# One token-block sum at the FFN entry: GpSimd in place of VectorE

**Profile.** How to read it: one execution, slowest core, us unless ns; L and a number is a source line. 1 busy time by engine, 2 the same in 40 slices (tenths; PEclk the granted TensorE clock), 3 DMA queues, 4 the chain that set the end, 5 groups by cost and what they waited for, 6 DMA issues and landing times.

```text
span 2797.4 us, 58520 instructions
## 1 busy us (share of the span) xinstructions
PE 2671.3 (95%) x23168; PEld 2421.9 (87%) x23168; DVE 1813.0 (65%) x2988; ACT 1342.4 (48%) x2520; POOL 142.0 (5%) x248
## 2 busy tenths in 40 slices
PE   7999998999999999899998999998989999999998
PEld 6998898999999878799997666666989999998777
DVE  4334328888888778633105777775259888887786
ACT  5363216555454434624225777775065554554343
POOL 0000000000000120000111000000000000000210
PEclk9999999999999999999999999999999999999999
DMA  4122212222222886322457777767122222226874
GB/s 151 59 69 70 80 51 73 84 70 77 80 72 76 295 280 202 111 87 90 135 151 237 248 248 242 242 222 253 48 80 70 84 69 77 83 70 200 286 246 139
DMA packets 244835, 385.06 MB, mean 138 GB/s; under 512 B 16200, under 2 KB 144734, under 8 KB 244652
## 3 DMA queue, kind: packets, MB, share of 16 engines
q1 hardware_dynamic: 209776, 283.10, 31.6%
q0 software_dynamic: 25536, 90.69, 9.3%
q10 hardware_dynamic: 9340, 8.66, 1.0%
HBM read 309.74 MB, written 72.64 MB: 137 GB/s over the span
## 4 chain that ended last, share of the span: by engine, by line
PE 76%; DVE 7%; DMA 6%; issue 5%; ACT 5%; SPq 0%; POOL 0%; ACTq 0%; DVEq 0%; POOLq 0%
PE ps L416 19%; PE ps L417 19%; PE ps L418 19%; PE ps L1394 2%; PE ps L1314 2%; PE ps L1386 2%; PE ps L1326 2%; PE ps L1412 2%; PE ps L1358 2%; DMA wd_s<-d_two 1%; DMA d_two<-wd_s 1%; PE ps L425 1%; PE ps L426 1%; DMA d_two<-in_w_down_dram 1%; PE ps L542 1%
## 5 line engine op out<-in xcount | busy, mean ns | idle before, releaser
L416 PE MATMUL ps<-w_hi,act_hi 128*128 128x256 f32 x1600 | 460.2, 288 | 6.1 <-ACT v_all L769 1.7
L418 PE MATMUL ps<-w_hi,act_lo 128*128 128x256 f32 x1600 | 453.3, 283 | 0.0
L417 PE MATMUL ps<-w_lo,act_hi 128*128 128x256 f32 x1600 | 453.2, 283 | 0.0
L416 PE MATMUL ps<-t_hi,wa_hi 128*128 128x272 f32 x1408 | 405.9, 288 | 2.1 <-DVE up_u L2119 1.3
L417 PE MATMUL ps<-t_lo,wa_hi 128*128 128x272 f32 x1408 | 405.6, 288 | 0.0
L418 PE MATMUL ps<-t_hi,wa_lo 128*128 128x272 f32 x1408 | 404.3, 287 | 0.0
L416 PEld LDWEIGHTS ps<-w_hi,act_hi 128*128 128x128 f32 x1600 | 304.6, 190 | 16.5 <-issue 9.7
L416 PE MATMUL ps<-b_hi,wa_hi 128*128 128x272 f32 x1056 | 306.8, 291 | 11.5 <-ACT b_sum L1965 7.5
L417 PE MATMUL ps<-b_lo,wa_hi 128*128 128x272 f32 x1056 | 306.3, 290 | 0.0
L417 PEld LDWEIGHTS ps<-w_lo,act_hi 128*128 128x128 f32 x1600 | 305.7, 191 | 0.0
L418 PEld LDWEIGHTS ps<-w_hi,act_lo 128*128 128x128 f32 x1600 | 305.3, 191 | 0.0
(11 more groups left out here) (365 smaller groups left out, 5372.8 us busy)
## 6 DMA issues: line engine op xcount, KB each, us to landing
pk_raw<-in_cache_sb_k_dram SPq DMA_DIRECT2D x128, 384.0 KB, 3.7
w_raw<-in_w_up_dram SPq DMA_DIRECT2D x88, 512.0 KB, 4.8
d_raw<-in_w_down_dram SPq DMA_DIRECT2D x154, 256.0 KB, 3.4
gated<-g_out POOLq DMA_DIRECT2D x44, 544.0 KB, 3.0
gt<-gated SPq DMA_DIRECT2D x44, 288.0 KB, 4.7
pv_hi<-in_cache_sb_v_dram SPq DMA_DIRECT2D x32, 384.0 KB, 4.1
pv_lo<-in_cache_sb_v_dram SPq DMA_DIRECT2D x32, 384.0 KB, 4.1
pv_raw<-in_cache_sb_v_dram SPq DMA_DIRECT2D x32, 384.0 KB, 4.7
```

What stands on the lines that cost most here:

```text
L416: pe.matmul(out, ahi, bhi, start=first, stop=False, **kw)
L417: pe.matmul(out, ahi, blo, start=False, stop=False, **kw)
L418: return pe.matmul(out, alo, bhi, start=False, stop=last, **kw)
```

**Old kernel.**

| | before |
|---|---|
| time, median of 3 runs | 2794.13 us (2787.39 to 2796.33) |
| profiled execution: time, span | 2799.0 us, 2797.4 us |
| TensorE busy | 2671.3 us, 95% |
| VectorE busy | 1813.0 us, 65% |
| ScalarE busy | 1342.4 us, 48% |
| GpSimd busy | 142.0 us, 5% (248 instructions) |
| chain that ended last | TensorE 76%, VectorE 7%, DMA 6%, issue 5%, ScalarE 5% |

**Reference program.**

```python
def conv_ffn(x, gain, w_up, cw, cb, w_down, past_rows):
    T = x.shape[1]
    up = rms_norm(x, gain) @ w_up            # (1088, 1024) @ (1024, 5632)
    ext = jnp.concatenate([past_rows, up], axis=1)
    conv = cb + sum(cw[j] * ext[:, j:j + T] for j in range(CONV_W))
    out = (jax.nn.silu(conv[..., :D_FF]) * conv[..., D_FF:]) @ w_down
    return out, ext[:, ext.shape[1] - (CONV_W - 1):]
```

**Patch.** GpSimd makes T3 in place of VectorE, behind a wait for the end of the turned tokens and for T1. T3 gets a semaphore of its own, `t3_ok`, and the counts that ScalarE waits for are renumbered. To free a semaphore, one scan in the attention of layer 1 signals `bs_scan` in place of `bs_edge`, with the waits renumbered.

```diff
@@ -360,7 +360,7 @@
 
         bs_k, bs_v = ([sem(f"bs_{n}{h}") for h in range(m)] for n, m in (("k", 2), ("v", 4)))
         st_ld, tl_out = sem("st_ld"), sem("tl_out")
-        bs_n, bs_edge, bs_b = sem("bs_n"), sem("bs_edge"), sem("bs_b")
+        bs_n, bs_b, t3_ok = sem("bs_n"), sem("bs_b"), sem("t3_ok")
         st_mm, st_ev, tl_ev = (sem(n) for n in ("st_mm", "st_ev", "tl_ev"))
         pad_ok, copied, y_out = sem("pad_ok"), sem("copied"), sem("y_out")
 
@@ -1581,11 +1581,11 @@
                 dve.wait_ge(bs_sig, 2 * G + 2)
                 if G % NGR == 0:
                     new = s_left[:, PAGES * P:PAGES * P + NQ]
-                    dve.tensor_tensor_scan(new[:, ::-1], new[:, ::-1], query_of[0:96, ::-1], 0.0, ALU.mult, ALU.add).then_inc(bs_edge, 1)
-                    dve.wait_ge(bs_edge, G // NGR + 1)
+                    dve.tensor_tensor_scan(new[:, ::-1], new[:, ::-1], query_of[0:96, ::-1], 0.0, ALU.mult, ALU.add).then_inc(bs_scan, 1)
+                    dve.wait_ge(bs_scan, G + G // NGR + 1)
                 dve.tensor_tensor_scan(c[:, ::-1], c[:, ::-1], zero1[0:96, 0:1].broadcast_to([96, 2 * P]),
                                        s_left[:, at + 2 * P:at + 2 * P + 1], ALU.mult, ALU.add).then_inc(bs_scan, 1)
-                dve.wait_ge(bs_scan, G + 1)
+                dve.wait_ge(bs_scan, G + G // NGR + 2)
                 dve.tensor_tensor(s, s, s_left[:, at + 1:at + 1 + w], ALU.mult).then_inc(bs_a, 1)
 
             def heads_out(b):
@@ -1972,14 +1972,17 @@
             if i == 0:
                 act.wait_ge(ft_ev, 24 * l + K0_DONE)
             elif i < 3:
-                act.wait_ge(t_add, 4 * l + i)
+                act.wait_ge(t_add, 3 * l + i)
             elif i == 3:
                 act.wait_ge(ft_ev, 24 * (l + 1))
-            elif i < 6:
-                act.wait_ge(t_add, 4 * l + i - 1)
+            elif i == 4:
+                act.wait_ge(t3_ok, l + 1)
+            elif i == 5:
+                act.wait_ge(t_add, 3 * l + 3)
             else:
                 act.wait_ge(t_lo, 7 * l + 4)
-                act.wait_ge(t_add, 4 * l + 4)
+                act.wait_ge(t_add, 3 * l + 3)
+                act.wait_ge(t3_ok, l + 1)
             act.activation(TB[i].hi[:, :, :], T_FROM[i][:, :, :], ACT.Copy).then_inc(t_hi, 1)
 
         def dve_t_lo(dve, l, i):
@@ -1995,9 +1998,10 @@
             dve.wait_ge(t_lo, 7 * l + 2)
             dve.tensor_tensor(t4.lo_f[:, :, :], b22.lo_f[:, :, :], t4.lo_f[:, :, :], ALU.subtract).then_inc(t_add, 1)
 
-        def dve_t3(dve, l):
-            dve.wait_ge(t_add, 4 * l + 1)
-            dve.tensor_tensor(t3.lo_f[:, :, :], b22.lo_f[:, :, :], t3.lo_f[:, :, :], ALU.subtract).then_inc(t_add, 1)
+        def pool_t3(pool, l):
+            pool.wait_ge(ft_ev, 24 * (l + 1))
+            pool.wait_ge(t_add, 3 * l + 1)
+            pool.tensor_tensor(t3.lo_f[:, :, :], b22.lo_f[:, :, :], t3.lo_f[:, :, :], ALU.subtract).then_inc(t3_ok, 1)
 
         def dve_t4(dve, l):
             dve.wait_ge(t_lo, 7 * l + 3)
@@ -2477,6 +2481,7 @@
                 pool.dma_start(kept_f[l][t0 * P:(t0 + nt) * P, :].rearrange("(t p) d -> p t d", p=P), x[:, t0:t0 + nt, :]).then_inc(x_kept, 16)
             pool.wait_ge(out_ev, CB + 36 * (l + 1))
             pool.dma_start(kept_f[l][SEQ:NTOK, :], x[0:NS, NPT, :]).then_inc(x_kept, 16)
+            pool_t3(pool, l)
             with pool.Fori(0, NFT) as u:
                 pool.wait_ge(gate_ok, u + (NFT * l + 1))
                 pool.dma_start(gated[l][bass.ds(u * P, P), :], g_out[:, :]).then_inc(g_st, 16)
@@ -2593,7 +2598,6 @@
             dve_t_lo(dve, l, 0)
             dve_t_lo(dve, l, 1)
             dve_t2(dve, l)
-            dve_t3(dve, l)
             dve_t_lo(dve, l, 2)
             dve_t4(dve, l)
             dve_t_lo(dve, l, 3)
```

**Forecast.** The prediction took VectorE to set the pace at each layer's FFN entry. Its likeliest case lost 2.7 us a layer, 5.4 in all, giving 2799.5 us; it predicted 2799 us, range 2791 to 2806.

**Outcome.** Run time stayed within half a per cent, up by 0.34%.

| | before | after |
|---|---|---|
| time, median of 20 runs each | 2793.36 us (2785.68 to 2800.5) | 2802.36 us (2797.76 to 2813.46) |
| ratio, 95% interval | | 1.0034 (1.0024 to 1.0044) |
| profiled execution: time, span | 2799.0, 2797.4 us | 2810.36, 2808.7 us |
| VectorE busy | 1813.0 us | 1817.7 us |
| ScalarE busy | 1342.4 us | 1341.9 us |

The kernel is slower by 9.0 us, 0.34%. VectorE has two operations fewer and is yet busy for 4.7 us more; GpSimd's two new operations add 12.5 us. The profiled execution after is at the long end of its runs: at the second operand's residual, ahead of everything that the change touches, it is already 7.2 us late (450.08 in place of 442.92 us).

The account below looks back on a forecast made before the run.

Parts of the forecast that it names:

- VectorE sets the pace at the entry, and T3 on VectorE was nearly free: At each layer's FFN entry, moving T3 frees 2.33 us on VectorE but starts the third residual only 0.3 us earlier.
- GpSimd takes about 5.0 us for the sum: At the FFN entry, GpSimd's T3, 2176 columns with two inputs read in turn, was estimated at about 5.0 us.
- The two may not read together: At the FFN entry, VectorE and GpSimd reading two tensors each cannot do so together; taken as likeliest; otherwise 2793.5 us.
- GpSimd gets in at the gap where VectorE waits for ScalarE, 2.7 us a layer, 2799.5 us: At the FFN entry, GpSimd starts T3 at 447.88, ends at 452.9 and delays the third residual from 450.21; likeliest case.
- The strongest way to a slower kernel, GpSimd ahead of T2, 4.7 us a layer, 2803.5 us: At the FFN entry, GpSimd runs 445.4 to 450.4 before T2; the third residual starts 4.7 us late, 0.34% more time.

**Why the prediction came out right.**

The kernel became slower by 9.0 us (2802.36 against 2793.36 us, ratio 1.0034, interval 1.0024 to 1.0044) because GpSimd and VectorE cannot both read two SBUF tensors at once. GpSimd's new sum T3 got in ahead of VectorE's sum T2, and T2 took 6.89 us in place of 2.43 in each layer, on the chain that ended last. With GpSimd only writing the same block the kernel took 2794.73 us (ratio 1.0002) and T2 2.42 us; with T2 taking one operand from PSUM instead, T2's work took 2.35 us beside the full GpSimd sum, and the kernel 2795.08 (one run).

- *VectorE sets the pace at the entry, and T3 on VectorE was nearly free.* Right. The move could win only what T3 took beyond ScalarE's rounding of T2. The prediction said 0.3 us a layer; with GpSimd only writing the block, the first unit's seventh product came 0.15 us earlier, in relation to the second operand's residual. The rest is a matter of reading: the prediction took the third residual's start before from the chain (450.21, where VectorE's timeline has 450.13) and counted no hand-overs between the engines (T2's end to the third residual's start took 2.10 us, of which 2.02 are ScalarE's). Taking 2.33 us off the busiest engine of the stretch was worth next to nothing, since the next operation waited for ScalarE anyhow.
- *GpSimd takes about 5.0 us for the sum.* Nearly right: 4.69 us from the end of the residual that held it, 4.72 beside a T2 with one SBUF operand. The recorded 6.26 us hold 1.57 us of waiting for that residual; with T3 made after T2, when nothing was ahead of it, the record was 4.89 us.
- *The two may not read together.* Right, and the likeliest case by the prediction. The Trainium skill, SBUF — State Buffer, in the section "Who interferes with whom", says that a VectorE instruction with two SBUF inputs contends with a GpSimd instruction that reads SBUF, and not with one that only writes it; the trace and runs agree on both halves (6.89 us against 2.42). Its section "SBUF: two separate sides" calls it an exclusive lock that whichever starts first keeps for the whole instruction; here too the runs agree, each held operation ending 2.3 us after GpSimd's.
- *GpSimd gets in at the gap where VectorE waits for ScalarE, 2.7 us a layer, 2799.5 us.* This step failed. By the prediction's own figures GpSimd is ready at 443.71 us, while the second residual still runs, yet the forecast gave it its turn only after T2, and named no reason why it should not come at the end of that residual. In the trace after, GpSimd, ready since 450.94 us, had its turn when the residual ended at 452.51; T2, which waits for the residual's signal, started at 452.61 and was held. Whether this gap of 0.10 us let GpSimd in, or whether it would have gone next in any case because it had been waiting, is not shown: in every run in which a VectorE operation kept GpSimd waiting, the next one started behind such a gap. With T3 made to wait until T2 was done, the predicted case came about: T2 took 2.43 us, the residual behind it 5.22, and the kernel 2799.16 us.
- *The strongest way to a slower kernel, GpSimd ahead of T2, 4.7 us a layer, 2803.5 us.* This is what happened, and its price was near, in part by luck. The sum by rows of layer 0: T2 longer by 6.89 - 2.43 = 4.46; T3's 2.33 gone; ScalarE's 2.02 us and two hand-overs exposed, 2.08. That is 4.2 us; measured 4.29 from the second residual to the third. The prediction's 4.7 (its own rows give 4.64) held too long a turn for GpSimd, 5.0 us in place of 4.69. TensorE adds 0.8, which the prediction did not have: after 4.96 us of idling its third product ran at the lower clock (granted clock 0.50), and the next VectorE operation, which adds that product's result, started 19.60 us after the second residual in place of 14.51. With 5.10 us in layer 0 and 4.94 in layer 1 to the seventh product, the two entries lost 10.0 us where 9.4 were predicted, within the interval of the measured 9.0 (6.7 to 12.3).
- *The range* held the time, but the likeliest figure, 2799, lay low because the chances between the two places for GpSimd's turn were put the wrong way round. It was wide enough for either place, so that it held the time says nothing of which one GpSimd took.

**What to carry to other kernels.**

In these runs work moved from VectorE to GpSimd ran beside VectorE where VectorE's operation had one SBUF operand or GpSimd's only wrote (GpSimd work that reads a single SBUF tensor was not run); a sum of two SBUF tensors beside another is a queue of two, and GpSimd's turn is the longer one (4.7 us against 2.4 for 128x2176 float32). Ask first what the freed engine would do with the time: here it would have waited 2.1 us for ScalarE, so there were 0.15 us a layer to win and 5 to lose. In a trace look for an operation that takes longer than its equals on the same shape: the wait for the other engine is not shown as idle time.

**What the hardware showed that was not expected.**

- A held operation counts as busy, on both engines: VectorE's busy time rose from 1813.0 to 1817.7 us with two operations fewer, and at the entry no idle time is put down to GpSimd: ScalarE's 8.67 us are put down to VectorE's T2.
- A GpSimd sum that was kept waiting went ahead of the next of VectorE's dependent operations, which started 0.10 us after the end of the one before; with T3's first operand taken from another block the order was the same (T2 6.88 us).
- TensorE's clock. The granted clock by stretches (window; length; busy us of each engine with counts; granted clock, DMA share, GB/s), for the third product after the change, in both layers, then for the same product before:

```profile
464.10:468.60 4.50, 4.45 (x20) 4.48 (x21) 4.50 (x2) 3.79 (x2) 0.00 (x0) 0.50 0.00 0
...
2099.40:2103.90 4.50, 4.41 (x19) 4.44 (x20) 4.50 (x2) 3.83 (x2) 0.00 (x0) 0.50 0.00 0
```

```profile
452.70:455.70 3.00, 3.00 (x24) 3.00 (x24) 3.00 (x2) 2.22 (x2) 0.00 (x0) 1.00 0.00 0
```

After idling 4.96 and 5.11 us TensorE came back at 1.2 GHz, and 20 of the third product's 24 matmuls took 4.5 us (19 in layer 1), where before, after an idle time of 0.27 us, all 24 took 3.0 us at 2.4 GHz. With T3 made after T2, TensorE idled 3.30 and 3.57 us and came back at the lower clock too, for 13 matmuls in layer 0 and for all 24 in layer 1. So the hold cost more at the seventh product than on VectorE: 5.10 us against 4.29 in layer 0 with the change.
